# A decoder layer with 32 streamed experts: h is put into the accumulators by TensorE, its buffer holds expert weights for a while, and the last norm reads PSUM

### What is the reference?

```python
h = h + cross_attention(rmsnorm(h, ln_x_g[l]), mem, ...)
h = h + moe_ffn(rmsnorm(h, ln_moe_g[l]), w_router[l], b_router[l], w1[l], b1[l], w2[l], b2[l])
return rmsnorm(h, ln_f_g)

# moe_ffn: top-4 of 32 experts for each token; for each expert, over its tokens
hcat = xb @ w1[e] + b1[e]                    # 1024 x 2048
glu = jnp.minimum(hcat[:, 0::2], 7.0)
lin = jnp.clip(hcat[:, 1::2], -7.0, 7.0)
act = glu * jax.nn.sigmoid(1.702 * glu) * (lin + 1.0)
y = act @ w2[e] + b2[e]                      # 1024 x 1024, added to the tokens with their gates
```

### Which lines change?

- TensorE opens the four accumulators with ident times h in float32 instead of zeros times zeros in bf16. The adds of h after the loop go.
- From then on h's buffer is free, and so are glu, lin, sig and actb until the first activation. SyncE loads units 4 and 5 of expert 1 into these two places; GpSimd copies each into its slot of expert_ring when expert 0 has used it, and VectorE's first activation waits for the first copy.
- The load of the first half of expert 1's down weights is issued ahead of the bias loads instead of behind them.
- The last norm squares and scales straight out of PSUM: two squares of 1024 columns instead of four of 512 with partial sums; three of the four output halves come from VectorE, the fourth from ScalarE and then GpSimd.
- The buffers of the branch for more than 64 tokens on one expert move to bias_f.

```diff
+        spare_at = at[0] - 5 * GW
+        early_unit = [ring_row[:, spare_at:spare_at + UNIT], h[:, :, :].rearrange("p t d -> p (t d)")]
...
@@ SyncE
+            def load_early(n):
+                sp.dma_start(early_unit[n], w1[0, 1, 4 * P:6 * P, :].rearrange("(p a) n -> p a n", a=2)[:, n, :]
+                             ).then_inc(early_loaded[n], 16)
+
+            sp.wait_ge(xs_done, XH)
+            load_down(1, 1, 0)
             for done in lo_ready:
                 sp.wait_ge(done, len(PIECES))
             for copy in range(4):
                 rows = slice(copy * NE, (copy + 1) * NE)
                 sp.dma_start(bias_f[rows, 0:2 * D], b1[0]).then_inc(bias_loaded, 16)
                 sp.dma_start(bias_f[rows, 2 * D:3 * D], b2[0]).then_inc(bias_loaded, 16)
-            sp.wait_ge(xs_done, XH)
-            load_down(1, 1, 0)
             sp.wait_ge(piece_used, len(PIECES))
             load_down(0, 0, 1)
+            load_early(0)
             sp.wait_ge(xo_done, XH)
             sp.wait_ge(router_done, 1)
             load_down(1, 1, 1)
+            sp.wait_ge(h_placed, 1)
+            load_early(1)
             sp.wait_ge(ranked, 1)
...
-            with sp.Fori(0, deep // 2) as pair:
+            refill_own(0, 0)
+            sp.wait_ge(up_used, 8)
+            load_up(1, 1, 3)
+            refill_down(0, 0)
+            refill_own(1, 1)
+            refill_shared(1, 1)
+            refill_down(1, 1)
+            with sp.Fori(1, deep // 2) as pair:
...
-            sp.wait_ge(bias_split, 5)
+            sp.wait_ge(early_copied[1], 1)
             sp.dma_start(lnf, ln_f_g.partition_broadcast(P)).then_inc(lnf_loaded, 16)
@@ GpSimd
-            step(nc.gpsimd.memset(zeros_b, 0.0), loop_zeroed, 2)
-            step(nc.gpsimd.memset(y_sb, 0.0), loop_zeroed, 3)
+            step(nc.gpsimd.memset(y_sb, 0.0), loop_zeroed, 2)
...
+            for n in range(2):
+                pool.wait_ge(early_loaded[n], 16)
+                pool.wait_ge(up_used, 5 + n)
+                nc.gpsimd.tensor_copy(expert_ring[:, 4 + n, :], early_unit[n]).then_inc(early_copied[n], 1)
+                pool.wait_ge(early_copied[n], 1)
+            pool.sem_inc(expert_loaded[2], 16)
+            pool.wait_ge(lnf_loaded, 16)
+            pool.wait_ge(last_scaled, 1)
+            nc.gpsimd.tensor_tensor(hn[:, 1, GW:2 * GW], y_more, lnf[:, GW:2 * GW], ALU.mult).then_inc(last_final, 1)
@@ ScalarE
             for t in range(TT):
-                norm_stats(4, t, h, lambda t, half: (glu, lin, sig, actb)[2 * t + half], residual_added(2))
+                if t == 0:
+                    act.wait_ge(tile0_scattered, 1)
+                else:
+                    act.wait_ge(scattered, NE + 1)
+                nc.scalar.activation(h[:, 1, :], banks(2 * t, 2 * t + 2).rearrange("p b n -> p (b n)"), ACT.Square,
+                                     accum_out=ssq[:, t, 0:1]).then_inc(squares_done, 1)
+                act.wait_ge(squares_done, t + 1)
+                nc.scalar.activation(std[:, t:t + 1], ssq[:, t, 0:1], ACT.Sqrt, bias=eps[:, :],
+                                     scale=1.0 / D).then_inc(std_ready, 1)
+            act.wait_ge(rstd_ready, 2)
+            nc.scalar.activation(y_more, ps[:, 3, :], ACT.Copy, scale=rstd[:, 1:2]).then_inc(last_scaled, 1)
@@ VectorE, each activation
                 dve.wait_ge(h_done, e + 1)
+                dve.wait_ge(early_copied[0], 1)
@@ VectorE, after the last expert
-                for n in range(2):
-                    cols = slice(n * GW, (n + 1) * GW)
-                    nc.vector.tensor_tensor(h[:, t, cols], ps[:, 2 * t + n, :], h[:, t, cols],
-                                            ALU.add).then_inc(residual_ready, 1)
...
+            def final_rows(t, half):
+                cols = slice(half * GW, (half + 1) * GW)
+                nc.vector.scalar_tensor_tensor(out=hn[:, t, cols], in0=ps[:, 2 * t + half, :], scalar=rstd[:, t:t + 1],
+                                               in1=lnf[:, cols], op0=ALU.mult, op1=ALU.mult).then_inc(rows_final, 1)
...
+            inverse_rms(0)
+            final_rows(0, 0)
+            inverse_rms(1)
+            final_rows(0, 1)
+            final_rows(1, 0)
@@ TensorE
-            pe.wait_ge(loop_zeroed, 3)
-
+            pe.wait_ge(loop_zeroed, 2)
+
+            pe.wait_ge(residual_ready, 8)
             for bank in range(4):
-                nc.tensor.matmul(ps[:, bank, :], zeros_b[:, 0:P], zeros_b,
-                                 start=True, stop=False, skip_group_check=True)
+                last = nc.tensor.matmul(ps[:, bank, :], ident[:, :], h[:, bank // 2, (bank % 2) * GW:(bank % 2 + 1) * GW],
+                                        start=True, stop=False, skip_group_check=True)
+            last.then_inc(h_placed, 1)
```

More of the change, by code:

```diff
@@ L134, in build @@
         logitsT = pbuf[:, 256:512]
-        zeros_b = pbuf[:, 1280:1536].bitcast(BF16)
         def scratch(slot, a=0, b=UNIT):
@@ L227, in build @@
         assert at[0] == 3 * RING * PIECE
[L230 to L233, removed]
+        y_more = bias_f[:, 0:GW]
+        xgT_more = bias_f[:, GW:2 * GW].rearrange("p (c s) -> p c s", c=KC)
+        sgT_more = bias_f[:, 2 * GW:2 * GW + T]
+        glu_more, lin_more, sig_more = (bias_f[:, 2 * GW + T + n * GW:2 * GW + T + (n + 1) * GW] for n in range(3))
+        early_unit = [ring_row[:, spare_at:spare_at + UNIT], h[:, :, :].rearrange("p t d -> p (t d)")]
         def up_slot(odd, k):
@@ L271, in build @@
         odd_loaded = [sem(f"odd_loaded{v}") for v in range(2)]
+        early_loaded = [sem(f"early_loaded{n}") for n in range(2)]
+        early_copied = [sem(f"early_copied{n}") for n in range(2)]
         last_loaded = sem("last_loaded")
@@ L274, in build @@
         gains_turned = sem("gains_turned")
-        rows_done, rows_final = sem("rows_done"), sem("rows_final")
+        rows_done, rows_final, last_final = sem("rows_done"), sem("rows_final"), sem("last_final")
         logits_done, logitsT_ready = sem("logits_done"), sem("logitsT_ready")
@@ L279, in build @@
         consts_ready, masks_ready = sem("consts_ready"), sem("masks_ready")
-        loop_zeroed = sem("loop_zeroed")
+        loop_zeroed, h_placed = sem("loop_zeroed"), sem("h_placed")
+        squares_done, rstd_ready, last_scaled = sem("squares_done"), sem("rstd_ready"), sem("last_scaled")
         x_squared = [sem(f"x_squared{t}") for t in range(TT)]
@@ L366, in turned_rows @@
             return ps[:, 4 + c // 2, (c % 2) * T:(c % 2 + 1) * T]
+        lnf = h[:, 0, :]
         def mp(i):
@@ L514, in _ @@
                     cols = slice(half * GW, (half + 1) * GW)
-                    sp.wait_ge(rows_final, 2 * t + half + 1)
+                    if 2 * t + half < 3:
+                        sp.wait_ge(rows_final, 2 * t + half + 1)
+                    else:
+                        sp.wait_ge(last_final, 1)
                     sp.dma_start(out[0, t * P:(t + 1) * P, cols], hn[:, t, cols]).then_inc(out_stored, 16)
@@ L816, in _ @@
                 nc.scalar.activation(bias_parts[first:P, :], bias_f[first:P, :], ACT.Copy).then_inc(bias_split, 1)
-            act.wait_ge(loop_zeroed, 3)
+            act.wait_ge(loop_zeroed, 2)
             act.wait_ge(table_ready, 2)
@@ L831, in more_blocks @@
                             act.wait_ge(m_glu, n)
-                            nc.scalar.activation(sig, glu, ACT.Sigmoid, scale=ALPHA).then_inc(m_sig, 1)
+                            nc.scalar.activation(sig_more, glu_more, ACT.Sigmoid, scale=ALPHA).then_inc(m_sig, 1)
                             act.wait_ge(m_actturn, n)
@@ L1311, in more_blocks @@
                             dve.wait_ge(m_up, n)
-                            nc.vector.tensor_scalar_min(as_banks(glu), h_pair[:, :, :, 0], LIMIT).then_inc(m_glu, 1)
-                            nc.vector.tensor_scalar(as_banks(lin), h_pair[:, :, :, 1], LIMIT, -LIMIT, ALU.min,
+                            nc.vector.tensor_scalar_min(as_banks(glu_more), h_pair[:, :, :, 0], LIMIT).then_inc(m_glu, 1)
+                            nc.vector.tensor_scalar(as_banks(lin_more), h_pair[:, :, :, 1], LIMIT, -LIMIT, ALU.min,
                                                     ALU.max).then_inc(m_lin, 1)
@@ L1316, in more_blocks @@
                             dve.wait_ge(m_lin, n)
-                            nc.vector.scalar_tensor_tensor(out=lin, in0=lin, scalar=1.0, in1=sig, op0=ALU.add,
-                                                           op1=ALU.mult).then_inc(m_dve, 1)
+                            nc.vector.scalar_tensor_tensor(out=lin_more, in0=lin_more, scalar=1.0, in1=sig_more,
+                                                           op0=ALU.add, op1=ALU.mult).then_inc(m_dve, 1)
                             dve.wait_ge(m_dve, n)
                             dve.wait_ge(m_glu, n)
-                            dve.wait_ge(act_turned, e + over + 1)
-                            nc.vector.tensor_tensor(actb, lin, glu, ALU.mult).then_inc(m_act, 1)
```

(24 more changed lines are left out.)

### Where does the old version spend its time?

One profiled execution on the slowest core, in us unless ns is written; L12 is line 12 of the kernel. 1 busy time (PEld: TensorE's weight loads), 2 busy tenths in 40 slices (PEclk: granted clock), 3 DMA queues, 4 the chain that ended last, 5 costly groups with the idle time before them and its releaser, 6 DMA issues.

```text
span 1216.6 us, 17781 instructions
## 1 busy us (share of the span) xinstructions
PE 1119.0 (92%) x7071; PEld 551.4 (45%) x7073; DVE 386.9 (32%) x777; ACT 256.2 (21%) x380; POOL 118.8 (10%) x98
## 2 busy tenths in 40 slices
PE   7999999995999999999999999999999999999886
PEld 7978887983333433333333333333433333333332
DVE  7987955337211221111121211111221221111113
ACT  7655445545200110000011100000110110000002
POOL 7442234432000000000000000000000000000000
PEclk9999999998999999999999999999999999999999
DMA  7643334957999999999999999999999999999995
GB/s 265 244 147 102 112 109 145 409 181 286 397 428 428 429 427 429 428 428 429 429 429 427 429 429 428 429 410 430 428 428 429 430 426 430 429 428 428 429 427 232
DMA packets 49267, 444.23 MB, mean 365 GB/s; under 512 B 5664, under 2 KB 5712, under 8 KB 24400
## 3 DMA queue, kind: packets, MB, share of 16 engines
q1 hardware_dynamic: 49232, 443.74, 88.3%
HBM read 442.67 MB, written 1.05 MB: 365 GB/s over the span
## 4 chain that ended last, share of the span: by engine, by line
PE 48%; DMA 43%; DVE 6%; ACT 1%; issue 1%; SPq 0%; DVEq 0%; ACTq 0%
DMA expert_ring<-in_w_dram 43%; PE ps L1736 19%; PE ps L1419 13%; PE ps L1759 7%; PE ps L1768 2%; PE ps L1720 2%; PE ps L1516 1%; DVE w_lo L901 1%; PE ps L1744 1%; PE ps L1608 1%; PE ps L1633 1%; DVE expert_ring L1016 1%; ACT front_ring L845 1%; DVE odd_down L1055 0%; DVE expert_ring L1017 0%
## 5 line engine op out<-in xcount | busy, mean ns | idle before, releaser
L1736 PE MATMUL ps<-expert_ring,front_ring 128*64 128x512 f32 x1504 | 338.7, 600 | 52.5 <-DMA expert_ring<-in_w_dram 47.6
L1736 PEld LDWEIGHTS ps<-expert_ring,front_ring 128*64 128x64 f32 x1504 | 103.7, 138 | 274.9 <-issue 190.3
L1338 DVE TENSOR_SCALAR front_ring<-ps 128x512 f32<-128x512 f32 x32 | 22.1, 692 | 426.2 <-PE ps L1676 426.2
L1759 PE MATMUL ps<-expert_ring,front_ring 128*64 128x512 f32 x544 | 120.6, 595 | 2.7 <-DMA expert_ring<-in_w_dram 1.8
L841 ACT ACTIVATE front_ring<-front_ring 128x512 f32<-128x512 f32 x32 | 20.1, 630 | 464.7 <-DVE front_ring L1338 464.7
L555 POOL TENSOR_TENSOR w_lo<-front_ring,w_hi 128x512 fp32r<-128x512 f32 x68 | 102.6, 1513 | 153.9 <-ACT w_hi L603 153.8
L1736 PE MATMUL ps<-odd_up,front_ring 128*64 128x512 f32 x512 | 113.4, 595 | 1.7 <-issue 1.5
L1759 PE MATMUL ps<-odd_down,front_ring 128*64 128x512 f32 x480 | 106.3, 595 | 0.8
L603 ACT ACTIVATE w_hi<-front_ring 128x1024 fp32r<-128x1024 f32 x68 | 71.2, 1055 | 46.4 <-PE ps L1419 45.5
L1355 DVE CAST front_ring<-bias_rows 128x64 bf16 (+1 forms) x31 | 6.0, 195 | 232.2 <-PE ps L1759 232.2
L1759 PEld LDWEIGHTS ps<-expert_ring,front_ring 128*64 128x64 f32 x544 | 37.7, 137 | 75.8 <-issue 68.4
(11 more groups left out here) (249 smaller groups left out, 1209.5 us busy)
## 6 DMA issues: line engine op xcount, KB each, us to landing
expert_ring<-in_w_dram SPq DMA_DIRECT2D x127, 2048.0 KB, 24.9
odd_up<-in_w_dram SPq DMA_DIRECT2D x32, 2048.0 KB, 25.5
odd_down<-in_w_dram SPq DMA_DIRECT2D x32, 2048.0 KB, 23.1
front_ring<-in_w_in_dram SPq DMA_DIRECT2D x28, 512.0 KB, 4.2
front_ring<-in_wkv_x_dram SPq DMA_DIRECT2D x16, 512.0 KB, 3.6
front_ring<-in_w_out_dram SPq DMA_DIRECT2D x8, 512.0 KB, 3.7
front_ring<-in_wq_x_dram SPq DMA_DIRECT2D x8, 512.0 KB, 4.7
front_ring<-in_wo_x_dram SPq DMA_DIRECT2D x8, 512.0 KB, 8.7
```

The source lines that it names most:

```text
L1338: nc.vector.tensor_scalar_min(as_banks(glu), h_pair[:, :, :, 0], LIMIT).then_inc(glu_ready, 1)
L1736: last = nc.tensor.matmul(ps[64 * j:64 * j + 64, 4 + c, :], src[:, k, :], unit[:, j * 1024 + c * GW:j * 1024 + (c + 1) * GW], start=(k == ...
L1759: last = nc.tensor.matmul(ps[64 * n:64 * n + 64, 6, :], actT[:, kk % 4, kk // 4, :], slot[:, a * D + n * GW:a * D + (n + 1) * GW], start=F ...
```

### How fast was the old version?

| | before |
|---|---|
| time, median of 3 runs | 1217.98 us (1216.76 to 1218.56) |
| the profiled execution | 1218.37 us, span 1216.6 us |
| TensorE busy, its mean granted clock | 1119.0 us (92%), 0.992 |
| VectorE, ScalarE, GpSimd busy | 386.9, 256.2, 118.8 us |
| DMA queue q1 | 443.74 MB, 88.3% of 16 engines |
| read from HBM | 442.67 MB, 365 GB/s over the span |
| chain that ended last | TensorE 48%, DMA 43%, VectorE 6% |
| TensorE's waits for expert_ring loads in L1736 | 47.6 us in 39 waits |

### What happened to the run time?

The kernel needs nearly the same time, 0.21% less.

The changed kernel takes 1215.14 us (median of 19 runs, 1214.34 to 1217.86) against 1218.01 us (19 runs, 1216.20 to 1220.93): ratio 0.9979, 95% interval 0.9973 to 0.9985, so 1.8 to 3.3 us or just over 0.2% faster.

The account below looks back on a forecast made before the run. It took the stream of expert weights as the bound from about 308 us to near 1191 us. Its terms summed to -1.0 us, with 0.4 on top for the clock: 1216.6 us, range 1213.8 to 1218.7.

Parts of the forecast that it names:

- a load of 4.9 us taken out of the stream gives back only a small part of it: Weight stream before and behind 323.54 us: the queue, one load short, runs empty; of 4.9 us some 0.5 remains.
- h's products fit into the wait for the router: Four float32 products placing h, estimated at 1.9 us, lie inside the wait for the router's choice and add no time.
- GpSimd's copy: Copy of the first unit, estimated at 4.3 us from about 310 us, ends before the activation at 315; adds no time.
- the clock might stay up, with a chance of a third, and would then give 2 us: First gather and expert 0's up products: longer work for h keeps the clock up, about 2 us more won, 1214.8 us.
- the wait without a cause ahead of expert 0: 4.93 us before expert 0: if TensorE's code waits behind weights, the extra load costs up to 4 us, 1221 us.
- this code waits behind weights: Ahead of expert 0, TensorE's code may wait behind weights; the extra load then costs up to 4 us.
- The end: Last norm: the adds go and four squares become two; the chain ends about 0.5 us sooner, on GpSimd's multiply.
- 0.4 us for the clock: Put on top of the -1.0 us for the chance that longer work for h keeps the clock up.
- Within 0.2%: Whole kernel: time within 0.2% of before, chance 0.58, against faster 0.33 and slower 0.09.

### Why the prediction had the direction and the range right and the size wrong

**The measured cause.** The change gains 1.8 to 3.3 us of 1218. The traces separate it into three parts of nearly equal size: 0.8 us because expert 0 starts sooner after the router, 0.8 us because the stream of weights has 2 MB less to carry, and 0.7 us from the shorter last norm. They sum to 2.3 us, and the first two have one cause, the two units of expert 1's weights that are loaded before expert 0 begins. Without these early loads and with the load of down weights back in its place (moving it alone changed nothing, see below), but with all else, the time was 0.9994 of before (0.9982 to 1.0006); with them 0.9979 (0.9973 to 0.9985). The sooner start is passed on: over the four executions with the early loads the first refill of the down weights is issued 33.2 us after the ranking products (the router's last products on TensorE) on average, over the six without them and with no load delayed 34.2 us. What is left of the 3.1 us between the two profiled executions is mostly expert 0's up products, 15.92 against 16.61 us. Their time depends on when the granted clock comes back to 2.4 GHz (303.4 us in both executions, while expert 0 started at 297.99 us before and at 299.40 us after); over eleven executions of different kernels it was between 15.39 and 16.92 us, in no order of the edits.

**That a load of 4.9 us taken out of the stream gives back only a small part of it.** Right, by the mechanism forecast: with three loads issued between 304 and 316 us instead of four the queue empties before the next slots are free. At 322 to 325 us the changed kernel moves 66 GB/s, the kernel before 431. The size was a little low: 0.5 us forecast, 0.8 us measured (867.0 us from the first refill of the down weights to the last weights in three executions with the early units used, 867.64 to 867.95 us in the seven without; the one with a load delayed into the stream is left out). The forecast had 2.5 us of the 4.9 lost in the empty queue before that refill and 1.8 us behind it. Both are confirmed by what queue q1 moved. From the first of these loads to the refill, 304.49 to 323.54 us before and 305.06 to 324.12 us after (packets, MB, share of 16 engines):

```profile
q1 hardware_dynamic: 495, 7.32, 94.9%
```

```profile
q1 hardware_dynamic: 431, 6.29, 85.3%
```

In the 5 us from the refill on, before and after:

```profile
q1 hardware_dynamic: 148, 2.16, 101.6%
```

```profile
q1 hardware_dynamic: 85, 1.38, 82.1%
```

That is 1.03 MB less before the refill and 0.78 MB less behind it, 2.4 and 1.8 us at 430 GB/s; of the 2.10 MB taken out 0.29 MB or 0.7 us are left. From there to the last weights both kernels move 428 GB/s. When the units were loaded before expert 0 and once more in the stream, the stretch was back at 867.8 us.

**That h's products fit into the wait for the router.** Right, but with nothing to spare: they take 3.68 us, not 1.9. The size was taken from the scatter, which took 1.99 us with products that contract over 64 rows; these contract over 128. GpSimd's copy took 1.89 us, not 4.3. The error in both sizes cost nothing, since both lie in waits.

**That the clock might stay up, with a chance of a third, and would then give 2 us.** The condition came true and the price was wrong. With the longer products the gather runs at 2.4 GHz and takes 1.56 instead of 2.72 us. When only these products were put into the kernel before, the gather became just as short and the kernel took 1.0001 (0.9990 to 1.0012) of its time: TensorE's wait behind the gather grew from 4.93 to 6.34 us, and the clock fell to 1.2 GHz in that wait. The step that failed is that expert 0 waits for the gather. It does not.

**That the wait without a cause ahead of expert 0 could only make the kernel slower.** This is the term that was missing from the sum. The wait is for TensorE's code: in all eleven executions a packet of 16 KB on the queue named instruction begins 2.74 to 2.88 us before expert 0's first product, and both move together, from 6.66 and 9.41 us down to 3.25 and 6.03 us after the ranking products. The trace does not name the engine that a code packet is for; that it is TensorE's is read from this. These are the DMA views of 295 to 296 us before and of 296 to 297 us after:

```profile
q8 instruction: 1, 0.02, 5.8%
```

```profile
q8 instruction: 1, 0.02, 5.9%
```

In the changed kernel the packet begins 5.55 us after the ranking products, in the kernel before 6.36 us, and so expert 0 starts 0.8 us sooner. The Trainium skill, "Runtime: NRT & Kernel Launch", section "Instruction fetch mechanics", says that an engine's code comes in blocks of 16 KiB over a DMA queue of the sequencer's own, and that a taken branch out of the window fetched forces a fetch before execution goes on. The trace agrees in the size of the packet (0.02 MB) and in the place, the entry of the expert loop. The same section of the Trainium skill calls the cost of crossing a 16 KiB boundary mostly hidden; at this place it was not, 4.2 us in the kernel before (from 293.79 us, when the gathered rows were ready, to 297.99 us).

The prediction feared that this code waits behind weights, and that more weights in the queues make it worse. The first half is right: with the 2 MB load ahead of it delayed, so that the queues were empty, the code came 3.1 us sooner. In the ten other executions, with weights under way on all 16 engines, the code packet begins within 4 ns of the end of a weight packet; a weight packet takes 0.61 us, so one ends every 38 ns or so (an estimate, 0.61 us over 16). The Trainium skill, "DMA: Bandwidth & Descriptors", section "Queues, rings and completion order", says that a DMA engine takes turns between its queues packet by packet. The start of the code packet at the end of a weight packet agrees. But the delay of 3.1 us is that of five weight packets of 0.61 us, and why it is so long no run shows. The second half is wrong here for the packet that TensorE waits for: with the two early loads in the queues it comes 0.8 us sooner, not later. The early loads alone do it: without the moved load of the down weights it still came after 5.29 us. Moving that load alone does not (6.49 us), and 8 KB rows in the last load ahead of the packet in the kernel before do next to nothing (6.25 us). The next code packet is delayed as feared: it begins 5.45 to 6.17 us behind the first with the early loads and 3.11 to 3.17 us without them, but TensorE's products run on in that time. Why more loads in the queues let the first packet in sooner stays open.

**The end.** Forecast 0.5 us, measured 25.28 - 24.55 = 0.7 us. The two squares of 1024 columns took 1.02 and 1.00 us, the multiply on GpSimd 1.26 us.

So the forecast of -1.0 us and 0.4 us for the clock was made of 0.5 and 0.5 where 0.8 and 0.7 were measured, a clock term that is worth nothing, and no term for the code, which is worth 0.8. That the 0.4 us put on for the clock made up for half of the missing term was luck. "Within 0.2%" was the likeliest case in it; the measured gain lies just past that bound.

### What carries over to other kernels?

Price a load taken out of a saturated stream by the queue behind it: add up the loads issued up to the next issue that an engine must release; if they no longer reach it, the load saved turns into a hole, and here 0.8 of 4.9 us was left. Idle time that the profile gives to nothing, at the entry of a loop, can be a fetch of code: look in the DMA view for a 16 KB instruction packet just ahead of its end before pricing a faster step in front of it, since that step then gives nothing. And count short stages from an event of the program near them, because the front of two executions of the same kernel can differ by more than the gain.

### What did the runs show of the hardware?

- Expert 0 starts 2.7 to 2.9 us after the start of a 16 KB code packet. The packet itself takes 0.93 to 1.07 us. With weights in the queues it comes 5.25 to 6.66 us after the ranking products, with empty queues 3.25 us after them.
- The same is seen once more at expert 1: a later packet begins at 326.09 us before, with the queues full, and TensorE idles 1.51 us; in the changed kernel, with the queues empty, it begins at 324.90 us, and that wait is gone. It gives no time: from 5 us behind the refill of the down weights to the last weights both kernels move 428 GB/s.
- Four float32 products of 128 x 128 by 512 columns took 3.68 us at 2.4 GHz; four with 64 contracted rows, split in pairs over the two halves, took 1.99 us.
- After the gather TensorE is idle for 4.4 to 6.4 us, or 1.8 us where the queue was empty, and the granted clock is at 1.2 GHz when expert 0 begins, in all eleven executions; its up products take 15.4 to 16.9 us, those of expert 2 in the kernel before, all at 2.4 GHz, 13.95 us.
